# Where the projections of the next group's output gates stand in an eight-core decoder layer

## The edit

For all groups but the first, the four `rp` jobs leave the end of `project_rest`. The first of them stands in `cross` in place of `slot(2, 1)` ahead of the last head's sums, and the other three behind those sums, each followed by `slot(0.5, 0)`. In the round after the last group there are no such jobs, and `slot(2, 1)` stays. The slab of their weights is asked for when the first of them is planned, so it moves behind the two slabs of the memory keys. The first three loads of the last group's input (`xpre`) stand behind `cross`.

```diff
             between()
             slot()
+        if i == 0:
+            for _ in project_gates(i):
+                pass
+
+    def project_gates(i):
         w = P.slab("w_in", 2576)
         for cb in range(4):
-            P.add("rp", bank=P.pool(), frees=("rp.act",), w=w, c=cb, **a)
+            P.add("rp", bank=P.pool(), frees=("rp.act",), w=w, c=cb, s=i // NG, g=i % NG)
+            yield
...
-    def cross(ci, slot, late):
+    def cross(ci, slot, late, gates):
...
                 xs(h + 1)
-            else:
+            elif next(gates, True):
                 slot(2, 1)
             P.add("xl", bank=P.pool(), frees=("xln.act",), h=h, **b)
             slot(1, 1)
+        for _ in gates:
+            slot(0.5, 0)
...
-        if i == ngrp - 1:
-            for t in range(3):
-                P.add("xpre", t=t, at=P.x_last)
...
-        cross(ci, f.slot, bool(waits))
+        cross(ci, f.slot, bool(waits), project_gates(i) if i < ngrp else iter(()))
+        if i == ngrp - 1:
+            for t in range(3):
+                P.add("xpre", t=t, at=P.x_last)
```

## What the kernel has to compute

```python
h = rms_norm(x, norm_mix[l])
proj = h @ w_in[l]
qa, ka, va, qg, kg, vg, glr, rg = jnp.split(proj, offsets, axis=-1)
o_a = moba_attention(qa, ka, va, rp_table)                  # 8 heads
o_g = gla_chunked(qg, kg, vg, log_a)                        # 4 heads
o_g = rms_norm(o_g, g_norm[l]).reshape(B, T, G_WIDTH) * jax.nn.silu(rg)
x = x + jnp.concatenate([o_a, o_g], axis=-1) @ w_out[l]
h = rms_norm(x, norm_xattn[l])
...
s = jnp.einsum('bthd,bmhd->bhtm', qx, kx) * (X_HEAD_DIM ** -0.5)
p = jax.nn.softmax(s, axis=-1)                              # 4 memory heads
x = x + jnp.einsum('bhtm,bmhd->bthd', p, vx).reshape(B, T, D_MODEL) @ w_xo[l]
x = x + jnp.square(jax.nn.relu(rms_norm(x, norm_mlp[l]) @ w_up[l])) @ w_down[l]
```

## Baseline

| | us |
|---|---|
| median of three executions | 2232.2 |
| the three executions | 2232.2, 2536.06, 2227.76 |
| the profiled execution, its own time | 2232.19 |
| its span, slowest core | 2230.6 |
| spans of the eight cores | 2214.4 to 2230.6 |
| granted TensorE clock, mean by core | 0.975 to 0.981 |

### Its profile

How to read it: one execution, slowest core, us unless ns; L and a number is a source line. 1 busy time by engine, 2 the same in 40 slices (tenths; PEclk the granted TensorE clock), 3 DMA queues, 4 the chain that set the end, 5 groups by cost and what they waited for, 6 DMA issues and landing times.

```text
span 2230.6 us, 35995 instructions; the slowest of 8 cores (2214.4 to 2230.6 us)
## 1 busy us (share of the span) xinstructions
PE 2045.6 (92%) x10576; PEld 983.6 (44%) x10784; DVE 1112.1 (50%) x2103; ACT 1030.4 (46%) x2197; POOL 150.1 (7%) x247
## 2 busy tenths in 40 slices
PE   5877889989999999999899998999999999999898
PEld 2433344444444444444444444444454444444443
DVE  4465345553554635446366535556355544445434
ACT  3453254434555456554443444444555436554312
POOL 2000001000000000000000000000000000000000
PEclk9899999999999999999999999999999999999999
DMA  9879859998487632336234632336233352334343
GB/s 191 146 143 209 167 94 183 185 220 214 104 202 188 207 131 87 123 107 227 102 124 151 216 134 99 129 123 219 95 113 138 137 189 90 131 112 144 114 151 114
DMA packets 98243, 331.91 MB, mean 149 GB/s; under 512 B 7480, under 2 KB 57032, under 8 KB 70544
## 3 DMA queue, kind: packets, MB, share of 16 engines
q0 software_dynamic: 78544, 243.62, 42.8%
q1 hardware_dynamic: 19520, 85.98, 11.3%
HBM read 331.75 MB, written 50.33 MB: 171 GB/s over the span
## 4 chain that ended last, share of the span: by engine, by line
PE 73%; DMA 9%; DVE 6%; ACT 6%; issue 6%; ACTq 0%; SPq 0%; DVEq 0%; POOLq 0%
PE pbank L882 18%; PE pbank L874 17%; PE pbank L717 8%; PE pbank L755 4%; PE pbank L845 4%; PE pbank L853 4%; PE pbank L765 4%; PE pbank L866 4%; PE pbank L721 4%; DMA sb_wsl<-w_in 2%; DMA wcopy<-sb_VA 2%; PE pbank L711 2%; DMA sb_wsl<-w_up 1%; DVE sb_hAC L1081 1%; DMA sb_wsl<-w_out 1%
## 5 line engine op out<-in xcount | busy, mean ns | idle before, releaser
L953 ACT ACTIVATE sb_PT<-pbank 128x512 bf16<-128x512 f32 (+3 forms) x640 | 327.9, 534 | 418.1 <-DVE pbank L1135 337.0
L874 PE MATMUL pbank<-sb_hAC,sb_wsl 128*128 128x512 bf16 (+2 forms) x2077 | 447.7, 360 | 15.0 <-DVE sb_hAC L1081 6.6
L874 PEld LDWEIGHTS pbank<-sb_hAC,sb_wsl 128*128 128x128 bf16 x2112 | 196.7, 98 | 225.5 <-issue 22.9
L882 PE MATMUL pbank<-sb_wsl,sb_big 128*128 128x512 bf16 x1124 | 268.5, 381 | 11.3 <-DVE sb_big L1234 5.4
L1222 DVE SCALAR_TENSOR_TENSOR sb_x<-pbank,sb_stat,sb_x 128x512 f32<-128x512 f32 x256 | 191.2, 748 | 164.5 <-PE pbank L882 162.3
L1234 DVE TENSOR_TENSOR sb_big<-sb_rtmp 128x512 bf16<-128x512 bf16 x256 | 108.7, 425 | 302.6 <-ACT sb_rtmp L1026 302.2
L1026 ACT ACTIVATE sb_rtmp<-pbank 128x512 bf16<-128x512 f32 x256 | 152.1, 597 | 176.4 <-PE pbank L874 168.2
L755 PE MATMUL pbank<-sb_QTx,sb_KTx 73*128 73x512 bf16 (+3 forms) x640 | 224.4, 352 | 4.4 <-ACT sb_rlx L1019 1.5
L765 PE MATMUL pbank<-sb_PT,sb_VA 128*128 128x512 bf16 (+3 forms) x603 | 209.9, 350 | 10.8 <-ACT sb_PT L953 10.5
L882 PE MATMUL pbank<-sb_kmT,sb_big 128*128 128x512 bf16 x876 | 206.2, 380 | 1.2
L717 PE MATMUL pbank<-sb_hAC,sb_wsl 128*128 128x512 bf16 x781 | 183.4, 389 | 20.6 <-DMA sb_wsl<-w_in 17.5
(11 more groups left out here) (161 smaller groups left out, 2274.6 us busy)
## 6 DMA issues: line engine op xcount, KB each, us to landing
sb_wsl<-wcopy POOLq DMA_DIRECT2D x139, 1024.0 KB, 5.3
sb_kmT<-wcopy POOLq DMA_DIRECT2D x43, 1024.0 KB, 5.4
wcopy<-sb_wsl SPq DMA_DIRECT2D x18, 1024.0 KB, 8.0
out<-sb_x SPq DMA_DIRECT2D x32, 512.0 KB, 6.6
sb_x<-x SPq DMA_DIRECT2D x28, 512.0 KB, 9.1
sb_xt<-x SPq DMA_DIRECT2D x27, 512.0 KB, 6.0
sb_wsl<-w_in POOLq DMA_DIRECT2D x13, 1024.0 KB, 22.5
sb_wsl<-w_up POOLq DMA_DIRECT2D x12, 1024.0 KB, 16.3
```

Source lines behind the costliest of these rows:

```text
L874: i = e.matmul(bank[:, c0:c1], wk[:, k, cb * 128:(cb + 1) * 128], hAC[:, HC, k, c0:c1], start=k == 0, stop=k == 7)
L882: i = e.matmul(bank[:, :], big[:, k, tsl], wk[:, k, :], start=k == 0, stop=k == 7)
L953: e.activation(PT[:, j.n % 4, j.c:512], bank[:, j.c:512], AF.Exp).then_inc(S["ex.act"], 1)
```

## Expected

The prediction took TensorE, busy for 92% of the span, to bound the kernel. From 2232 us it took 18 us of waits and 5 us of slow matmuls and added 7 us for table loads: 2216 us, range 2192 to 2242 us.

## Timing with the edit

The kernel needs nearly the same time, 0.26% more.

| | before | after |
|---|---|---|
| median of 20 executions, us | 2229.78 | 2234.73 |
| after / before | | 1.0026, 95% interval 1.0017 to 1.0034 |
| the profiled execution, its own time, us | 2232.19 | 2231.11 |
| its span, slowest core (core 2 in both), us | 2230.6 | 2229.6 |
| granted TensorE clock, mean by core | 0.975 to 0.981 | 0.983 to 0.987 |

A forecast was written before the change was run, and what follows sets the result against it.

The forecast's parts named there:

- both sides of the sum: Whole kernel: 18 and 5 us taken off TensorE's waits and slow matmuls, against 7 us added by ScalarE's table loads.
- the gain: Cross-attention, seven of eight groups: 18 us of covered waits and 5 us from slow matmuls, 23 us gained.
- the price: ScalarE's gate evictions: exponentials and logarithms between the Silu add table loads, of which 7 us reach TensorE.
- half of the at most 54 us: ScalarE: up to three more load pairs a group, 7.7 us each, 54 us in all; half counted, 27 us.
- a quarter of that half: Added table loads: a quarter of 27 us, 7 us, reaches TensorE as later pv products and later free banks.
- the waits of the product `xo`: First cross-attention product: four projections of about 1.9 us each cover its waits; about 18 us can go.
- matmuls that ran slow behind the gaps: Behind the cross-attention gaps: slow matmuls give back up to 1.3 us a group; half counted, 5 us.
- the two waits that the forecast counted: First cross-attention product: 16.3 us for probabilities that VectorE scales and 4.8 us for exponentials; about 18 us can go.
- the wait of the `pv` products for exponentials: Across the kernel: pv products wait another 10.5 us for exponentials; no gain from it entered the sum.
- The rival: Every extra load happens and shows as waits of pv and the residual's banks: 54 against 23 us, 2263 us; no chance given.

## Review

### Why the prediction was wrong

The change made the kernel 0.26% slower (2234.73 us), where 2216 us, 0.7% faster, was forecast. That the time lay inside 2192 to 2242 us is partly luck: both sides of the sum were too small, the gain by some 10 us and the price by some 31.

**The main cause of the outcome is table loads of ScalarE.** The Silu of the four gate projections used to follow each other; now logarithms and exponentials stand between them, and the kernel has 47 loads of 1.283 us where it had 17. With Silu replaced by a function that needs no load, the changed kernel took 2186.37 us, 1.81% less than the kernel before, while the same replacement in the old order gained only 0.35%. The difference between what the two orders lose to loads, (1.0026 - 0.9819) - (1 - 0.9965) = 1.72%, is 38 us, give or take 9 (the three intervals joined as squares): about all of the 38.5 us that 30 added loads take.

**The step that failed is the price of the loads.** The prediction saw them, and counted half of the at most 54 us as happening, 27 us; 38.5 us happened. Then it let a quarter of that half, 7 us, reach TensorE; some 38 us did. That quarter rested on no row of the stretch. Behind the last sums over the keys of the cross-attention, where the projections now stand, the loads left ScalarE no time to spare in the fullest rounds: in the seventh it worked 10.8 us with hardly a gap, 7.7 us of it table loads, and the `pv` products, the `qk` products and the residual product `xo` waited for its exponentials and evictions. The price per load differs by round. Without loads the third and seventh rounds, which have eight each, were 10.7 and 9.0 us shorter, and the rounds with four or six were 4.6 to 5.2 us shorter.

The Trainium skill, page "ScalarE: Activation LUTs", section "Rules for kernel authors", says to group functions by table-set and to do all of one set before switching. The run that put three of the four Silu of a round together, with 16 loads fewer, agrees: it was 0.93% faster than the changed kernel. That page's section "What ACT_TABLE_LOAD costs" adds a drain of about 1380 ns to each load of 1283 ns. Here the trace shows the 1283 ns, but an eviction begins 0.01 us behind the end of its load (a load of 1.28 us from 1861.09, its eviction from 1862.38) and the next load 0.01 us behind the eviction, so no such drain is to be seen. By the page's sum 30 loads would be 80 us, an estimate; 38 us, give or take 9, were measured. A switch costs ScalarE a little more than the load all the same, since evictions of one table overlap: four exponentials took 1.96 us together, where one alone takes 0.60.

**The gain was right in kind and counted too small.** It was forecast that the four projections, 1.9 us each, cover the waits of the product `xo`, 18 us, and that 5 us come back from matmuls that ran slow behind the gaps. In the changed kernel its wait for the scaled probabilities fell from 16.3 to 2.8 us. With the loads out of both orders, on the slowest core of each, the two waits that the forecast counted fell from 21.7 to 4.2 us, 17.5 us, as forecast. What was counted too small is the rest. TensorE's busy time in the seven stretches from the projections to the MLP fell from 486.6 to 473.5 us, 13 us where 5 were counted, and the wait of the `pv` products for exponentials, which the prediction names and does not count, fell from 10.8 to 4.3 us. In all the new place was worth some 33 us against the 23 us forecast, and that is with the rest of the rounds some 9 us longer, because smaller weights of `slot` around the sums push attention steps there. That was not foreseen. With the old weights, the four projections in one run and 17 loads as before, the rest of the rounds was 0.1 us longer in sum, and that kernel was 1.05% faster than the kernel before, 23 us: the forecast gain, without the price.

**The rival had the mechanism.** The prediction named, as the strongest way to a slower kernel, that every added load happens and shows as waits of the `pv` products and of the residual's banks, 54 us against 23 us, 2263 us. The mechanism is what happened, with 30 of the at most 42 loads: 38 us against 33 us.

### What to carry to other kernels

Before a ScalarE function moves into a stretch with other functions, write down the order of the functions on that engine and count the switches of tables: here 30 more at 1.28 us ate a gain of 33 us, and the same work in one run, without added loads, made the kernel 23 us faster. Price work on a side engine by its load in the stretch where it lands and by how many results the bottleneck has in hand there, not by its mean share of the span. When a kernel spreads filler by weights, a slot that is taken out somewhere is paid for elsewhere: look at the rest of the round too.

### What the runs showed of the hardware

The granted clock of TensorE fell behind waits of one to three us, in rounds that were otherwise busy. In the seventh round of the changed kernel, TensorE waited 1.28 us before 1866.94, 1.53 us before 1868.85 and 2.92 us before 1872.67. The windows of core 2 (us, busy times, then the granted clock, the third figure from the end):

```profile
1863.30:1868.60 5.30, 2.70 (x11) 1.06 (x11) 1.33 (x3) 5.23 (x6) 0.00 (x0) 1.00 0.94 363
1868.70:1875.40 6.70, 3.63 (x9) 1.30 (x10) 0.43 (x1) 5.13 (x8) 0.00 (x0) 0.50 0.23 95
1875.50:1893.40 17.90, 16.84 (x97) 8.09 (x95) 10.78 (x15) 10.71 (x25) 0.53 (x1) 1.00 0.03 5
```

The clock was whole through the first wait, fell to the lower of its two levels, 1.2 and not 2.4 GHz, at the end of the second, ahead of the longest one, and was whole again from 1875.5. In the kernel before, the same is seen in the fifth round, where TensorE waited 2.42 us for exponentials, up to 1343.56, and 4.19 us for the scaled probabilities, up to 1349.73:

```profile
1341.10:1344.30 3.20, 0.78 (x5) 0.48 (x5) 1.38 (x3) 1.58 (x3) 0.00 (x0) 1.00 0.54 223
1344.40:1349.70 5.30, 1.14 (x3) 0.15 (x2) 2.42 (x5) 3.11 (x9) 0.00 (x0) 0.50 0.00 2
1349.70:1354.50 4.80, 4.76 (x13) 1.79 (x14) 2.06 (x5) 1.04 (x3) 0.00 (x0) 0.50 0.00 0
```

There the clock fell behind the shorter wait, before the longer one began, and TensorE was then busy for 4.76 of 4.80 us at half the clock. Eight matmuls that take 1.89 us at the upper level took 3.09 us in the one round and 3.23 us in the other. So in these rounds a wait cost more than its length. Without loads, each of the seven rounds of the changed order was granted 1.00 from its projections to its MLP (core 5).
